# 76 TensorE products of a tile of ones ahead of the first norm of a two-block model kernel

## What was changed

Two tiles of 2048 columns each are filled with ones by VectorE at the start. TensorE waits for both and then makes 76 products of them into the two acc banks, in seven groups given by count, width and offset in elements. No instruction reads the results; the banks are overwritten later. All 76 stand ahead of the wait for the sum of squares in TensorE's program.

```diff
@@ -264,7 +264,24 @@
+        warm_w = place("warm_w", 4 * S, FREE, F32R)
+        warm_x = place("warm_x", 4 * S, FREE + 8 * TILE, F32R)
+        warm_ready = sem("warm_ready")
+        WARM = ((16, 512, 0), (10, 512, 32), (10, 512, 16), (10, 512, 8), (10, 256, 0), (10, 256, 32), (10, 128, 0))
+
+        def warm_dve(dve):
+            nc.vector.memset(warm_w[:, :].bitcast(F32), 1.0).then_inc(warm_ready, 1)
+            nc.vector.memset(warm_x[:, :].bitcast(F32), 1.0).then_inc(warm_ready, 1)
+
+        def warm_pe(pe):
+            pe.wait_ge(warm_ready, 2)
+            for count, n, shift in WARM:
+                for i in range(count):
+                    nc.tensor.matmul(acc[i % 2][:, 0:n], warm_w[:, P * (i % 8):P * (i % 8 + 1)],
+                                     warm_x[:, shift + S * (i % 2):shift + S * (i % 2) + n], start=True, stop=True)
+
         def norm_pe(pe, c):
+            warm_pe(pe)
             pe.wait_ge(params_in, 32)
             pe.wait_ge(sq_added, c["add"] + KD - 1)
             nc.tensor.matmul(ss[:, :], ones, hn[0][:, :], start=True, stop=True).then_inc(sq_summed, 1)
@@ -292,6 +309,7 @@
         def norm_dve(dve, c, gain):
+            warm_dve(dve)
             for k in range(1, KD):
```

## The computation

```python
def rms_norm(x, w):
    xf = x.astype(jnp.float32)
    y = xf * lax.rsqrt(jnp.mean(xf * xf, axis=-1, keepdims=True) + EPS)
    return (y * w.astype(jnp.float32)).astype(x.dtype)

def hybrid_layer(x, pre_mix_norm, w_in, ...):
    h = rms_norm(x, pre_mix_norm)
    proj = h @ w_in
    ...
```

## The kernel as it stood

| | |
|---|---|
| median of 3 runs | 2159.99 us (2157.79 to 2170.74) |
| profiled execution: time, span | 2157.79 us, 2157.8 us |
| TensorE busy (PE) | 2109.7 us, 98% |
| VectorE busy (DVE) | 1213.1 us, 56% |
| ScalarE busy (ACT) | 906.3 us, 42% |
| GpSimd busy (POOL) | 325.6 us, 15% |
| share of TensorE in the chain that ended last | 92% |

### One profiled run, no edit

One profiled execution on the slowest core, in us unless ns is written; L12 is line 12 of the kernel. 1 busy time (PEld: TensorE's weight loads), 2 busy tenths in 40 slices (PEclk: granted clock), 3 DMA queues, 4 the chain that ended last, 5 costly groups with the idle time before them and its releaser, 6 DMA issues.

```text
span 2157.8 us, 26841 instructions
## 1 busy us (share of the span) xinstructions
PE 2109.7 (98%) x9776; PEld 1698.0 (79%) x9776; DVE 1213.1 (56%) x1663; ACT 906.3 (42%) x1282; POOL 325.6 (15%) x266
## 2 busy tenths in 40 slices
PE   6999999999999999999999999999999999999999
PEld 5778888878868888877766888888878878888887
DVE  5898755765366665226544566653354465666522
ACT  6883445434254444224564444442242354444311
POOL 0002121220122222001302122210000011222100
PEclk9999999999999999999999999999999999999999
DMA  7323322122323233221111333232222122323321
GB/s 234 93 77 92 86 74 69 59 69 69 101 65 97 94 94 120 94 86 59 59 40 50 97 94 94 95 116 96 80 77 88 51 78 88 98 97 97 114 94 66
DMA packets 81481, 188.96 MB, mean 88 GB/s; under 512 B 19824, under 2 KB 40432, under 8 KB 81392
## 3 DMA queue, kind: packets, MB, share of 16 engines
q1 hardware_dynamic: 81392, 187.75, 27.6%
HBM read 178.28 MB, written 9.44 MB: 87 GB/s over the span
## 4 chain that ended last, share of the span: by engine, by line
PE 92%; DVE 4%; ACT 2%; issue 1%; DMA 0%; POOL 0%; SPq 0%; ACTq 0%; DVEq 0%; POOLq 0%
PE acc L253 23%; PE acc L255 23%; PE acc L254 23%; PE bank L1726 1%; PE bank L1245 1%; PE bank L229 1%; PE bank L230 1%; PE bank L231 1%; PE acc L2634 1%; PE acc L2633 1%; PE acc L2632 1%; PE bank L2017 1%; PE bank L253 1%; PE bank L255 1%; PE bank L254 1%
## 5 line engine op out<-in xcount | busy, mean ns | idle before, releaser
L253 PE MATMUL acc<-HH,whi 128*128 128x512 f32 x1600 | 642.1, 401 | 7.1 <-DVE wlo L191 4.5
L255 PE MATMUL acc<-HH,wlo 128*128 128x512 f32 x1600 | 624.4, 390 | 0.0
L254 PE MATMUL acc<-HL,whi 128*128 128x512 f32 x1600 | 623.5, 390 | 0.0
L185 ACT ACTIVATE whi<-raw 128x1024 fp32r<-128x1024 f32 (+1 forms) x293 | 324.2, 1108 | 573.5 <-PE acc L255 543.4
L191 DVE TENSOR_TENSOR wlo<-raw,whi 128x1024 fp32r<-128x1024 f32 (+1 forms) x293 | 400.9, 1369 | 287.8 <-ACT whi L185 287.8
L253 PEld LDWEIGHTS acc<-HH,whi 128*128 128x128 f32 x1600 | 301.1, 188 | 74.1 <-DVE wlo L191 11.0
L255 PEld LDWEIGHTS acc<-HH,wlo 128*128 128x128 f32 x1600 | 300.5, 188 | 64.0
L254 PEld LDWEIGHTS acc<-HL,whi 128*128 128x128 f32 x1600 | 301.1, 188 | 62.0 <-issue 4.1
L253 PE MATMUL acc<-FH,whi 128*128 128x512 f32 x528 | 208.9, 396 | 0.0
L255 PE MATMUL acc<-FH,wlo 128*128 128x512 f32 x528 | 208.6, 395 | 0.0
L254 PE MATMUL acc<-FL,whi 128*128 128x512 f32 x528 | 208.5, 395 | 0.0
(11 more groups left out here) (394 smaller groups left out, 2673.1 us busy)
## 6 DMA issues: line engine op xcount, KB each, us to landing
raw<-w SPq DMA_DIRECT2D x257, 512.0 KB, 3.5
raw<-w SPq DMA_DIRECT2D x48, 704.0 KB, 4.0
X<-x SPq DMA_DIRECT2D x4, 512.0 KB, 5.2
x_dram<-small SPq DMA_DIRECT2D x8, 256.0 KB, 4.4
xt_dram<-small SPq DMA_DIRECT2D x8, 256.0 KB, 3.6
a_dram<-l_am SPq DMA_DIRECT2D x8, 256.0 KB, 3.7
l_xt<-xt_dram SPq DMA_DIRECT2D x8, 256.0 KB, 3.5
l_x<-x_dram SPq DMA_DIRECT2D x8, 256.0 KB, 3.3
```

Source lines behind the costliest of these rows:

```text
L185: nc.scalar.activation(hi[:, 0:kt * P], raw[u % RAW][:, 0:kt * P], ACT.Copy).then_inc(w_hi_ready, 1)
L253: nc.tensor.matmul(a[:, :], wh, tile(hi, k), start=start and k == 0, stop=False)
L254: nc.tensor.matmul(a[:, :], wh, tile(lo, k), start=False, stop=False)
L255: last = nc.tensor.matmul(a[:, :], wl, tile(hi, k), start=False, stop=stop and k == kt - 1)
```

## Measured

Run time stayed within half a per cent, up by 0.5%.

The kernel with the change took 2176.48 us (median of 5 runs, 2173.02 to 2179.1), the kernel before in the same comparison 2166.0 us (5 runs, 2157.79 to 2170.74). The ratio is 1.005, with a 95% interval of 1.0029 to 1.007: slower by half a per cent, 6 to 15 us. The profiled execution of after took 2173.02 us, with a span of 2171.2 us; that of before, the fastest of its five, had a span of 2157.8 us. The difference of the two spans is 13.4 us.

What follows compares the result with a forecast made beforehand. A serial chain at the start (ScalarE squares, VectorE sum, TensorE product with ones, then first projection product) was taken as the bound. 11.5 us late, less about 1 and about 2, gave +8.5 on 2160: 2168 us, range 2160 to 2177.

Steps and rivals of the forecast that it cites:

- The memsets are off the path: At the start on VectorE, idle until 5.64 us: both memsets fit ahead of its first sum, ending at about 5 us.
- The 76 products take 18 us: In TensorE's queue ahead of the product with ones: 18 us in all, so that product starts 11.5 us late, near 23.
- It takes 1 us back itself, being fast: At the norm's product with ones on TensorE: it then runs fast, which gets back about 1 us.
- About 2 us come back, as some 12 projection products are no longer slow: At the first projection products on TensorE: some 12 no longer start 0.42 us apart, which gets back about 2 us.
- slowest case: Shifted-offset products stay 0.42 us apart, clock falls in the 3.7 us pause: 25.5 us, nothing back, 2181 us; over 1% slower: 0.06.
- The rest of the run stays as it was: After 17.25 us TensorE is busy nearly to the end: the delay moves nearly everything, and nothing is removed.
- faster case: Rest of the run: spacing of 0.23 us shrinks by 3 ns on some 7,900 wide products, for 24 us; over 1% faster: 0.08.

## Afterwards

### Why the prediction was right

The prediction was 2168 us from a base of 2160, a cost of 8.5 us, and called the change within 1%. Measured were 2176.48 against 2166.0 us, 10.5 us or a ratio of 1.005 (1.0029 to 1.007). The time lies in the range of 2160 to 2177, close to its upper end, since the kernel before itself ran at 2166.0 in that comparison; the call of within 1% was right. In a second comparison the same two kernels took 2178.83 and 2161.4 us, a ratio of 1.0073 (1.0046 to 1.01): still within 1%, but a time just outside that range.

**The main cause.** The 76 products stand ahead of the norm's product with ones in TensorE's queue, and TensorE comes to that product only when they are through. The sum of squares is ready at 11.8 us, but the product starts at 22.01 us instead of 11.46, and all that follows hangs on it. At the sixteen narrow products, 29.54 us into the kernel before, the kernel is 9.25 us late, and nothing makes this up later, as TensorE is busy for 98% of the span. The rest of the measured difference comes from drops of the granted clock later in the run, 4.2 us of the 13.4 between the two first profiles.

Two kernels show the part of the delay. One had no added products, but kept TensorE waiting until 21.23 us: it was 9.4 us late at the narrow products and took 1.0059 (1.0041 to 1.0077) of the time before, so the wait without the products is enough. The other kept the memsets and 14 of the products, which end before the sum is ready: 1.0001 (0.9982 to 1.0019). With 152 products the delay at the same place was 22.2 us and the ratio 1.0121 (1.0078 to 1.0165). In the second comparison, executions with the same mean granted clock of 0.991 took 2169.7 to 2170.1 us for the kernel before and 2178.6 to 2179.5 us with the change: about 9 us, the delay.

**The memsets are off the path: right.** They were put at about 5 us; they end at 5.14 us, and VectorE's first sum is not late (5.61 us against 5.64).

**The 76 products take 18 us: right, a little high.** They take 17 us. The first thirteen are slow, 0.43 us apart, which lasts 5.7 us, and the engine then goes to 0.23 us; 4.9 us and 11 wide products had been taken for the slow part. The 256 wide ones are 0.12 us apart and the 128 wide ones 0.11, not 0.19 and 0.145, which makes the sum too long by 1.7 us. The 0.145 was the duration of a row of eight divided by eight, and that duration holds the run-out of the last one; start to start those products are 0.11 us apart in the kernel before as well. The three offsets make no difference: 0.23 us in each of the three groups. So the product with ones is 10.55 us late and not 11.5.

**It takes 1 us back itself, being fast: right.** It took 1.07 in place of 2.05 us.

**About 2 us come back, as some 12 projection products are no longer slow: this step failed.** Only 0.3 us came back (9.58 us late at the first projection product, 9.25 at the narrow ones), no more than in the kernel without added products, where it was 0.4 us. TensorE pauses for 3.74 us between the product with ones and the first projection product, while the other engines make the root, the scaling, HH and HL. Three products after that pause the clock was at the lower level again (from 27.9 us on; granted clock 0.54 from 28.2 to 31.6 us), and the next eight went slowly, 0.43 us apart. What the warming had won was spent in the pause. The kernel with 14 products shows the same: granted clock 0.50 from 16 to 22 us, and the first wide products as slow as ever. The forecast had put this fall only into its slowest case; it came in all four profiles of kernels that had products ahead of the pause.

The clock is not the whole of it. TensorE stood idle for 0.17 us ahead of the fourth projection product until the low part of the second weight unit was made (27.96 us), and the seventh could not have started before the second tile of HL was ready at 29.17 us. Even with the clock at its upper level throughout, some 1.3 us would have come back and not 2 (an estimate: the thirteenth product at about 30.7 us, against 22.48 in the kernel before). So of the 1.7 us missing about 1 is the clock, and the rest the wait for inputs that the slow TensorE of the kernel before had covered.

The Trainium skill, page "TensorE: Matmul & The Clock Gate", section "Why this matters for your kernels", says that a long enough idle gap between bursts of products sends the clock back to its lower level. The traces agree behind the 3.74 us pause in the three kernels that had products ahead of it (14, 76 and 152). Behind a pause of 3.18 us later in the kernel before the clock fell in one execution and not in another.

The error of 1.7 us in this step and the 1 us by which the 76 products were put too long are of opposite sign. That left the total near, by luck: 8.5 forecast, 9.25 in the trace.

**The rest of the run stays as it was: right for the delay, which keeps its size, but later drops of the clock had no term.** Identical executions differ by up to 12 us (2157.9 to 2170.1 us in 20 runs of the kernel before), as the granted clock falls to the lower level at some of six places of the program, in each execution at others. One and the same pause of 3.18 us near 635 us was followed by products 0.23 us apart in one execution of the kernel before and 0.43 us apart in another. The two first profiles, 13.4 us apart, therefore overstate the delay by some 4 us. Such drops need neither the change nor the products: the kernel without added products had 37.5 us at the lower level, the kernel before up to 30.7, and that with 152 had 6.8 us. But none of ten executions with the change had a mean granted clock above 0.994, while 12 of 20 of the kernel before had 0.997 or 0.998. So more drops most likely go with the change, and they would explain the 17.4 us of the second comparison; what brings them stays open.

The same page of the Trainium skill, section "Part 1: The HAM clock gate (the "warmup" mystery)", says that the monitor behind the clock runs free of the kernel's start, so that the moment of a transition varies between runs. The traces agree at the start: with the same products from 5.2 us on, the clock rose after 13, 11, 10 and 8 of them in four profiles.

**The other side.** The slowest case, 2181 us, wanted all 76 products slow. They were not: 63 of them ran at the upper level, whatever the offset. Its own terms (5 us, 25.5 us, a base of 2160 and 11.46) give 2179 us. Its other half, the fall of the clock in the pause, did happen. The faster case wanted a shorter spacing for the rest of the run; nothing of the kind is seen, as the distance between the two executions never fell below 9.2 us.

### What to carry to other kernels

Work that warms an engine must be done by the time the real input is ready; each us beyond that is paid in full if the engine is the one that sets the end. Here 14 products fit for free and 76 did not. And warming ahead of a pause bought little here: count only the instructions up to the next pause as fast, and ask what a faster engine would then wait for. A row of merged instructions holds the run-out of its last one, so take the spacing from start to start. Before a difference between two profiles is put down to a change, compare the distance of the two traces along the run. A step that comes all at once far from the change, with a drop of the granted clock, may be one execution's own; a second and a third profile of the kernel before cost little and tell.

### What the hardware did that was not expected

- The granted clock fell for 3.4 to 10.2 us at a time in a kernel that keeps TensorE 98% busy, with a cost of 0.3 to 0.4 us for each us of it; over an execution of the kernel before that made up to some 12 us of 2160 (2157.9 to 2170.1), more than the delay costs.
- When the engine rose from the lower to the upper level at the start, it had made 13 products in the first profile of the change, 11 in the second, 10 with the products twice and 8 with only 14: the same instructions from 5.2 us on, and another moment in each execution.
- Wide products at the upper level start 0.23 us apart (0.224 to 0.238) from a tile of ones at any of the offsets 0, 8, 16 and 32 elements, as real products of this kernel do. The Trainium skill, page "TensorE: Matmul & The Clock Gate", section "Back-to-back issue gap", gives N/2.4 + 2.5 ns for an isolated product, by which 512 columns would take an estimated 216 ns and 128 columns 56 ns, and 131 and 81 ns for a stream of weight loads and products. The trace has 232 and 111 ns, with a weight load of 188 ns for each product; the measurement decides.
- In the second profile of the kernel before the squares were ready late and the product with ones started at 12.89 us instead of 11.46. The 76 products would hide such a delay, as TensorE comes to this product at 22 us anyway.
